# A fused encoder layer: x's first half in two pieces of 256 tokens, its sums by columns, and TensorE's waits left empty

## What was changed

The first half of x is loaded, squared, summed, rooted and spread in two pieces of 256 tokens. The sums are products with the squares as the stationary operand and one column of ones as the moving one, so that they come as one column for 128 tokens; root and reciprocal work on 2 columns, a diagonal matrix and one product with ones spread the result over the partitions, and ScalarE copies it out of PSUM. The second piece is loaded behind ada[0] and w_kv[0]. `keep_busy` and the folds are gone. The products of k = 0 are put in another order around the second piece's sums.

```diff
-            def x_load(half, q):
-                sp.dma_start(xt[:, half, 2 * q:2 * q + 2, :], x_t[half, q]).then_inc(x_in[4 * half + q], 16)
+            def first_load(piece):
+                for j in range(2):
+                    n = 2 * piece + j
+                    sp.dma_start(xt[:, 0, 4 * j:4 * j + 4, piece_of(piece)[1]],
+                                 x_t[n].rearrange("p (k t) -> p k t", k=4)).then_inc(x_in[n], 16)
+            def second_load(q):
+                sp.dma_start(xt[:, 1, 2 * q:2 * q + 2, :],
+                             x_t[4 + q].rearrange("p (k t) -> p k t", k=2)).then_inc(x_in[4 + q], 16)
...
             sp.dma_start(const("identity"), consts[:, 0:P]).then_inc(load, 16)
-            for q in range(4):
-                x_load(0, q)
+            first_load(0)
             for k in range(NK):
+                if k == 1:
+                    first_load(1)
                 if k == 3:
...
             for q in range(4):
-                x_load(1, q)
+                second_load(q)
             sp.wait_ge(shift_sum, 5)
...
-            def add_rows(b, first=False, last=False):
-                return pe.matmul(bank[7], ones[:, :], x_sq[:, b, :], start=first, stop=last)
+            def sum_piece(piece):
+                for b in (6, 7):
+                    take(b, x_std, piece + 1)
+                for j in range(2):
+                    pe.wait_ge(x_squared, 2 * piece + j + 1)
+                    for t in range(2):
+                        block = slice((2 * piece + t) * P, (2 * piece + t + 1) * P)
+                        for k in range(4 * j, 4 * j + 4):
+                            sums = pe.matmul(bank[6 + t][:, SUM:SUM + 1], x_sq[:, k, block], ones[:, 0:1],
+                                             start=(k == 0), stop=(k == NK - 1))
+                sums.then_inc(x_ssq, 1)
+            def spread_piece(piece):
+                tokens = piece_of(piece)[1]
+                take(7, x_set, piece + 1)
+                pe.wait_ge(x_diag, piece + 1)
+                pe.matmul(bank[7][:, tokens], ones[:, :], x_sq[:, 2, tokens], start=True, stop=True
+                          ).then_inc(x_spread, 1)
...
-            def keep_busy(n):
-                for _ in range(n):
-                    pe.matmul(bank[5][:, 0:P], ones[:, :], ones[:, :], start=True, stop=True)
-            keep_busy(8)
-            take(7, x_std, 1)
-            pe.wait_ge(x_summed, 1)
-            add_rows(0, first=True)
-            keep_busy(2)
-            pe.wait_ge(x_folded, 3)
-            add_rows(4)
-            pe.wait_ge(x_folded, 4)
-            add_rows(6, last=True).then_inc(x_ssq, 1)
-            keep_busy(6)
+            sum_piece(0)
             take(6, scale_done, 1)
...
-            early = [p for p in PROJ[:N_FIRST] if p[1] < HT // 2]
-            late = [p for p in PROJ[:N_FIRST] if p[1] >= HT // 2]
-            keep_busy(10)
-            for piece, projections in enumerate((early, late)):
+            spread_piece(0)
+            def first_products(piece, tiles):
                 pe.wait_ge(h_lo[0], piece + 1)
-                for kind, s, b in projections:
+                for kind, s, b in tiles:
                     take_for(kind, s, b)
...
                     three_products(bank[b], s, wk if kind == "K" else wv, 0)
+            first_products(0, PROJ[0:2])
+            sum_piece(1)
+            first_products(0, PROJ[4:5])
+            spread_piece(1)
+            first_products(0, PROJ[5:6])
+            first_products(1, PROJ[2:4])
+            first_products(1, PROJ[6:N_FIRST])
             for k in range(1, NK):
...
-                        take(7, x_std, 2)
-                        pe.wait_ge(x_summed, 4)
+                        take(7, x_std, 3)
+                        pe.wait_ge(x_summed, 3)
                         for t in range(HT):
...
-            def squares(half, q):
-                act.wait_ge(x_in[4 * half + q], 16)
-                if half:
-                    act.wait_ge(x_ssq, 1)
-                act.activation(x_sq[:, 2 * q:2 * q + 2, :], xt[:, half, 2 * q:2 * q + 2, :], ACT.Square
+            def first_squares(piece):
+                tokens = piece_of(piece)[1]
+                for j in range(2):
+                    act.wait_ge(x_in[2 * piece + j], 16)
+                    act.activation(x_sq[:, 4 * j:4 * j + 4, tokens], xt[:, 0, 4 * j:4 * j + 4, tokens], ACT.Square
+                                   ).then_inc(x_squared, 1)
+            def second_squares(q):
+                act.wait_ge(x_in[4 + q], 16)
+                act.wait_ge(x_spread, 2)
+                act.activation(x_sq[:, 2 * q:2 * q + 2, :], xt[:, 1, 2 * q:2 * q + 2, :], ACT.Square
                                ).then_inc(x_squared, 1)
-            def root(half):
-                act.wait_ge(x_ssq, half + 1)
-                act.wait_ge(setup_dve, 1)
-                act.activation(std_c if half else r_x[:, 0, :], bank[7][:, 0:HT] if half else bank[7], ACT.Sqrt,
-                               bias=eps, scale=1.0 / D).then_inc(x_std, 1)
+            def root(n, columns, sums):
+                act.wait_ge(x_ssq, n)
+                if n == 1:
+                    act.wait_ge(setup_dve, 1)
+                elif n == 3:
+                    act.wait_ge(x_diag, 2)
+                act.activation(std_c[:, columns], sums, ACT.Sqrt, bias=eps, scale=1.0 / D
+                               ).then_inc(x_std, 1)
+            def set_piece(piece):
+                tokens = piece_of(piece)[1]
+                act.wait_ge(x_spread, piece + 1)
+                act.activation(r_x[:, 0, tokens], bank[7][:, tokens], ACT.Copy).then_inc(x_set, 1)
...
-            for q in range(4):
-                squares(0, q)
-            root(0)
+            first_squares(0)
+            root(1, slice(0, 2), ps[3][:, :, SUM])
             act.wait_ge(silu_mm, 1)
             act.activation(silu_rows[:, :], ps[0][:, :, :].rearrange("p a c -> p (a c)"), ACT.Copy).then_inc(silu_set, 1)
+            set_piece(0)
             split_w(0)
             high_h(0, 0, 0)
-            high_h(0, 0, 1)
+            first_squares(1)
+            root(2, slice(2, 4), ps[3][:, :, SUM])
             second_half = {6: (0, 1), 7: (2, 3)}
...
             scale_column(1)
+            set_piece(1)
+            high_h(0, 0, 1)
             for k in range(NK):
...
-            for n in range(3):
+            for n in range(4):
                 less_turns(n)
-            for q in range(4):
-                if q == 1:
-                    less_turns(3)
-                    link(dve.tensor_scalar(ang_r, ang_r, PI_IN, -PI_IN, ALU.min, ALU.max))
-                elif q == 3:
-                    link(dve.tensor_scalar(ang_c, ang_r, np.pi / 2, None, ALU.add))
-                dve.wait_ge(x_squared, q + 1)
-                dve.tensor_tensor(x_sq[:, 2 * q, :], x_sq[:, 2 * q, :], x_sq[:, 2 * q + 1, :], ALU.add
-                                  ).then_inc(x_folded, 1)
-                if q == 1:
-                    dve.wait_ge(x_folded, 2)
-                    dve.tensor_tensor(x_sq[:, 0, :], x_sq[:, 0, :], x_sq[:, 2, :], ALU.add).then_inc(x_summed, 1)
+            link(dve.tensor_scalar(ang_r, ang_r, PI_IN, -PI_IN, ALU.min, ALU.max))
+            link(dve.tensor_scalar(ang_c, ang_r, np.pi / 2, None, ALU.add))
             link(dve.tensor_scalar(turn_part[:, :], ang_c, PI_IN, -2 * np.pi, ALU.is_gt, ALU.mult))
...
-            def inverse_root(half, piece=None):
-                tokens = piece_of(piece)[1]
-                dve.wait_ge(x_std, half + 1)
-                dve.reciprocal(r_x[:, half, tokens], r_x[:, half, tokens]).then_inc(x_rstd, 1)
+            def inverse_root(n, blocks):
+                width = blocks.stop - blocks.start
+                dve.wait_ge(x_std, n)
+                dve.reciprocal(rstd_c[:, blocks], std_c[:, blocks]).then_inc(x_rstd, 1)
+                dve.wait_ge(x_rstd, n)
+                dve.tensor_tensor(root_diag[:, blocks, :], const("identity").unsqueeze(1).broadcast_to([P, width, P]),
+                                  rstd_c[:, blocks].unsqueeze(2).broadcast_to([P, width, P]), ALU.mult
+                                  ).then_inc(x_diag, 1)
...
                 if k == 0:
-                    dve.wait_ge(*((x_set, 1) if half else (x_rstd, piece + 1)))
+                    dve.wait_ge(x_set, 3 if half else piece + 1)
                 tokens = piece_of(piece)[1]
...
                 dve.wait_ge(x_squared, 4 + q + 1)
-                dve.wait_ge(x_summed, q)
+                if q > 1:
+                    dve.wait_ge(x_summed, q - 1)
                 dve.tensor_tensor(x_sq[:, 0:2, :], x_sq[:, 0:2, :], x_sq[:, 2 * q:2 * q + 2, :], ALU.add
...
             dve.tensor_tensor(scale_bias, param("b_scale"), param("norm_gain"), ALU.mult).then_inc(column_step, 1)
-            inverse_root(0, 0)
+            inverse_root(1, slice(0, 2))
             dve.wait_ge(silu_set, 1)
...
             low_h(0, 0, 0)
-            inverse_root(0, 1)
```

(29 more changed lines are left out.)

## The program it belongs to

```python
mod = jax.nn.silu(c) @ w_ada + b_ada
shift, scale, gate = jnp.split(mod, 3, axis=-1)
h = _rmsnorm(x, norm_gain) * (1.0 + scale[:, None, :]) + shift[:, None, :]
proj = h @ w_in                      # q, k, v, gate of group A and of group B
...                                  # windowed attention A, differential attention B
y = jnp.concatenate([ya * jax.nn.silu(ga), yb * jax.nn.silu(gb)], axis=-1) @ w_out
return x + gate[:, None, :] * y
```

## The kernel as it stood

| | us |
|---|---|
| median of 3 runs (lowest, highest) | 229.46 (228.15, 233.22) |
| the profiled execution | 228.12 |
| its span, slowest core (core 6) | 226.2 |
| spans of the 8 cores | 222.3 to 226.2 |
| granted clock: cores 0, 1, 2, 4, 5 / 3, 7 / 6 | 1.000 / 0.985 / 0.975 |
| TensorE busy | 208.3 (92%) |
| VectorE busy | 155.1 (69%) |
| ScalarE busy | 96.3 (43%) |
| the chain that ended last, share of the span | PE 63%, DVE 19%, ACT 7%, DMA 4%, issue 4% |

### Profiler output for the unedited kernel

How to read it: one execution, slowest core, us unless ns; L and a number is a source line. 1 busy time by engine, 2 the same in 40 slices (tenths; PEclk the granted TensorE clock), 3 DMA queues, 4 the chain that set the end, 5 groups by cost and what they waited for, 6 DMA issues and landing times.

```text
span 226.2 us, 2751 instructions; the slowest of 8 cores (222.3 to 226.2 us)
## 1 busy us (share of the span) xinstructions
PE 208.3 (92%) x979; PEld 154.9 (68%) x979; DVE 155.1 (69%) x265; ACT 96.3 (43%) x179; POOL 77.7 (34%) x82
## 2 busy tenths in 40 slices
PE   0988859999889999999999999999998999999994
PEld 0948647776675799888888658645676667578763
DVE  2769999999898999996653213306777776568313
ACT  2365245845864553333321211207436536965100
POOL 0000000000000520999659857952208896400000
PEclk9999999999995599999999999999999999999998
DMA  2999999999900003000037319499991328800002
GB/s 56 292 325 334 325 332 340 324 327 306 314 20 0 0 3 93 0 0 3 0 119 254 94 56 272 190 244 293 339 363 57 93 71 189 347 0 0 0 3 93
DMA packets 8511, 36.59 MB, mean 162 GB/s; under 512 B 1201, under 2 KB 1841, under 8 KB 6706
## 3 DMA queue, kind: packets, MB, share of 16 engines
q1 hardware_dynamic: 8498, 36.42, 50.4%
HBM read 35.89 MB, written 0.52 MB: 161 GB/s over the span
## 4 chain that ended last, share of the span: by engine, by line
PE 63%; DVE 19%; ACT 7%; DMA 4%; issue 4%; SPq 1%; DVEq 0%; ACTq 0%
PE ps L414 8%; PE ps L416 8%; PE ps L415 8%; PE ps L586 7%; PE ps L662 6%; DMA xt<-in_x_t 4%; PE ps L495 3%; PE ps L576 3%; PE ps L615 3%; DVE wk L1100 2%; PE ps L520 2%; DVE wv L1100 2%; DVE h_a L1091 2%; PE ps L545 2%; DVE ada_raw L1065 2%
## 5 line engine op out<-in xcount | busy, mean ns | idle before, releaser
L1435 POOL TENSOR_TENSOR rot<-kn,tab_kb 128x256 f32<-128x256 f32 x8 | 7.0, 900 | 77.8 <-DVE kn L1172 77.8
L1450 POOL TENSOR_TENSOR gate_in<-gate_in,small 128x512 f32<-128x512 f32 x16 | 17.1, 1068 | 16.5 <-DMA gate_in<-in_w_gate 16.5
L1453 POOL TENSOR_TENSOR gate_row<-gate_row,gate_in 128x512 f32<-128x512 f32 x16 | 21.3, 1328 | 1.3
L414 PE MATMUL ps<-wk,h_a 128*128 128x512 f32 x32 | 13.3, 417 | 4.8 <-DVE wk L1100 2.9
L1158 DVE TENSOR_REDUCE stat<-sq 128x8 f32<-128x512 f32 (+1 forms) x7 | 4.7, 668 | 16.9 <-ACT sq L824 10.0
L1080 DVE SCALAR_TENSOR_TENSOR xt<-xt,small,r_x 128x512 f32<-128x512 f32 (+1 forms) x17 | 13.7, 813 | 1.6 <-ACT r_x L844 1.5
L414 PE MATMUL ps<-wv,h_a 128*128 128x512 f32 x32 | 14.1, 440 | 0.7 <-ACT r_x L844 0.7
L415 PE MATMUL ps<-wv,h_a 128*128 128x512 f32 x32 | 13.7, 427 | 0.0
L416 PE MATMUL ps<-wv,h_a 128*128 128x512 f32 x32 | 13.6, 426 | 0.0
L414 PE MATMUL ps<-wv,h_b 128*128 128x512 f32 x32 | 13.2, 413 | 0.0
L414 PE MATMUL ps<-wk,h_b 128*128 128x512 f32 x32 | 13.0, 408 | 0.0
(11 more groups left out here) (231 smaller groups left out, 573.6 us busy)
## 6 DMA issues: line engine op xcount, KB each, us to landing
xt<-in_x_t SPq DMA_DIRECT2D x8, 512.0 KB, 8.8
w_slot<-in_w_kv SPq DMA_DIRECT2D x8, 512.0 KB, 10.4
gate_in<-in_w_gate SPq DMA_DIRECT2D x16, 256.0 KB, 3.3
ada_raw<-in_ada SPq DMA_DIRECT2D x3, 1024.0 KB, 14.9
ada_more<-in_ada SPq DMA_DIRECT2D x2, 1024.0 KB, 14.7
ada_third<-in_ada SPq DMA_DIRECT2D x2, 1024.0 KB, 16.6
w_qb<-in_w_own SPq DMA_DIRECT2D x1, 2048.0 KB, 9.7
w_qa<-in_w_own SPq DMA_DIRECT2D x1, 2048.0 KB, 10.1
```

The source lines that it names most:

```text
L414: pe.matmul(o, h_of(slot, 0, k), w[:, k, 0, 0:n], start=(k == 0), stop=False)
L1450: pool.tensor_tensor(gate_in[:, n % 2, :], gate_in[:, n % 2, :], silu_c[:, n // 2:n // 2 + 1].broadcast_to([P, CW]), ALU.mult).then_inc(ga ...
L1453: pool.tensor_tensor(gate_row[:, half], gate_row[:, half], gate_in[:, n % 2, :], ALU.add).then_inc(gate_sum, 1)
```

## Timing with the edit

Change in run time: +4.2%.

| | before | changed |
|---|---|---|
| median, us | 229.01 | 239.27 |
| lowest, highest, us | 228.15, 233.22 | 236.91, 241.16 |
| profiled execution, us | 228.12 | 239.67 |
| its slowest core's span, us | 226.2 (core 6) | 237.8 (core 0) |
| spans of the 8 cores, us | 222.3 to 226.2 | 231.6 to 237.8 |

The ratio is 1.0423 with a 95% interval from 1.026 to 1.0586: slower, and outside the range of the forecast.

The account below looks back on a forecast made before the run. VectorE was taken to bound the kernel where the change acts, busy 9.57 of 10 us in the loop over k. The sum was 229.5 - 1.4 = 228.1 us, in a range from 224.5 to 232.

Parts of the forecast that it names:

- the sum of the work ahead of the loop: Before VectorE's loop: 3.5 us of reciprocals go; diagonals, spreads, copies come, about 0.5 us each; 4.8 us remain behind ada[1].
- What counts is when VectorE begins the loop: Start of VectorE's steady loop, at 28.05 us before, is what counts; it was to come 0.8 to 1.8 us sooner.
- The DMA binds, ada[1] lands at 21.5 to 22.5, the loop starts at 26.3 to 27.3: Ahead of VectorE's loop, at DMA share 1.00, ada[1] lands when it did; the loop starts 0.8 to 1.8 us sooner.
- The first low part can come 4 us sooner than 22.05: Ahead of the loop, the first low part comes about 4 us sooner, worth little by itself: TensorE only gets ahead.
- The rest of the loop passes the start on: After the loop's start, ScalarE takes the last w_kv piece at 58.80 without load wait; wkva_raw leaves room.
- The way to a slower kernel: Without unused matmuls the clock stays low until 30 us; k = 0 products take 9.7 us, not 4.8: about 232.5.

## Review

### Why the prediction was wrong

The forecast was 228.1 us, no measurable change; the changed kernel takes 239.27.

**The main cause.** The sums of squares of x's first half are now 16 products for each of two pieces, with the squares as weights and one column of ones. They take 6.83 us a piece on the slowest core at TensorE's lower rate, 13.65 us in all, where the three 512-column sums took 3.4 us (1.13 us each). TensorE loads new weights for every one of them: its 32 weight loads for the first piece's sums fill 6.95 us. Both pieces' sums stand on the chain that VectorE's loop waits for: 13.25 of the 32 us from 8 to 40 go to them. VectorE, which has ada[1] since 23.91 us, idles 8.79 us for the root of the second piece, and its loop begins at 37.93 instead of 28.05 us. The 9.9 us come out of the end nearly as they went in: 11.6 us more on the slowest core. With a quarter of these sums and nothing else changed, the loop began at 28.4 us on average instead of 36.8 (27.9 before the change); cutting the second piece's alone gave 30.9. The low rate is a factor in this: the same sums take 3.63 us a piece at the higher one.

**The step that failed** is the sum of the work ahead of the loop. It listed what is removed (two reciprocals of 1.75 us, the folds, the row sums) and what is added (two diagonals, two spreads, two copies), and did not list the 32 column sums at all: their time was put at nothing. Of the terms that it did list, at about half a microsecond each, the diagonals took 0.42 us, the copies 0.38 and the spreads 1.05 to 1.20. The row that prices the column sums was there. TensorE in the kernel before, on its slowest core, the three wide sums and then the modulation's 8 products with one moving column, recorded as 16:

```profile
12.45 1.13 PE L420 MATMUL ps<-x_sq,ones 128*128 128x512 f32 x2 [0.78 <-DVE x_sq L1038]
...
14.04 1.12 PE L420 MATMUL ps<-x_sq,ones 128*128 128x512 f32 x2
...
15.38 1.12 PE L420 MATMUL ps<-x_sq,ones 128*128 128x512 f32 x2 [0.21 <-DVE x_sq L1034]
...
17.68 1.84 PE L453 MATMUL ps<-small,ada_raw 128*128 128x1 f32 x16
```

That is 0.115 us a record, so the 32 records of a piece cost at least 3.7 us. With a quarter of the sums TensorE took the second piece's up at 19.77 us on the earliest core; 3.7 us from there, an estimate of 23.5 us, would already have put the second root behind the landing of ada[1]. The Trainium skill, "TensorE: Matmul & The Clock Gate", section "LDWEIGHTS (loading the stationary operand)", gives a weight load as columns over 1.2 in nanoseconds, by estimate 107 ns for 128 columns. The traces agree at the higher rate, 3.63 us for 32 or 0.113 us each, and not at the lower, 6.83 us or 0.213 us each, where the measured figure decides.

**"What counts is when VectorE begins the loop": right.** Over all kernels run, and all cores with a mean granted clock of 0.9 or more, the span is that start plus 195 to 200 us on all cores but one (202.1).

**"The DMA binds, ada[1] lands at 21.5 to 22.5, the loop starts at 26.3 to 27.3": right as a bound, and not the bound that held.** The DMA share of 1.00 was read from 40 to 50 us, inside the loop; on the slowest core of the kernel before it was 0.99 to 1.01 from 8 to 28 us too, so the reading holds. With a quarter of the sums VectorE on the earliest core waited 4.75 us for ada[1], took it up at 21.74, and began the loop at 26.85. With the unused matmuls put back as well, the loop began at 26.1 to 28.2 us on the eight cores. In the changed kernel ada[1] was there when VectorE came for it, and the wait that ended last was that for the sums.

**"The first low part can come 4 us sooner than 22.05": wrong in the same step.** On the slowest core it came at 23.51, behind sums that ended at 16.3 us and modulation products of 3.57 us; with a quarter of the sums it came at 16.5 to 20.6 us.

**The rest of the loop passes the start on: right.** The last w_kv piece and wkva_raw were again taken up without a wait for their loads. From the loop's start to the root of x's second half each core took 0.3 to 1.5 us more than before.

**The way to a slower kernel was named half.** The clock was to fall for want of the unused matmuls and to make the products of k = 0 late, 232.5 us. It was low: the changed kernel's products started 0.43 us apart, on every core (21 of them are 9.0 us, not 9.7). Yet with the unused matmuls taken out of the kernel before, nothing else changed, the ratio was 1.0058 (0.9983 to 1.0133) and the loop began 1.0 us later; and with them put back into the changed kernel it was still 1.042 (1.0123 to 1.0718), and the clock fell during the column sums on four of eight cores. The low rate acts on the column sums as a factor: 3.63 us a piece at the higher and 6.83 at the lower. On the four cores that kept the higher rate the loop still began at 30.8 to 32.0 us, 3.5 us late on average, and 4.3 us later than with a quarter of the sums at that rate (31.4 less 27.1); on the four others it began 6.4 us later again. These 3.5 and 6.4 us are not the sums' alone: the matmuls put back stand ahead of and behind the first sums and take time there themselves, 1.58 us between these sums and the modulation's products at the higher rate and 2.91 at the lower. No run had all cores at the higher rate with all sums in place, so how the loss divides between the number of sums and the rate stays an estimate: by these cores some 3.5 us of the 8.9 by which the loop came later, as a mean of eight cores, would remain at the higher rate.

**What stays open.** The slowest two cores lost a further 2.4 to 3.6 us behind the root of x's second half, against their own times before, with a granted clock of 0.93 in core 0 between 150 and 190 us, 1.00 in the same core before; no run takes this apart.

### What to carry to other kernels

Price every instruction that a change adds, the narrow ones first: a float32 product with one moving column and 128 columns of weights is recorded as two matmuls, and each took 0.11 us at the higher rate and 0.21 us at the lower, whatever little it computes. Turning the operands so that the output is narrow saves on the engines that read it (a reciprocal of 0.17 us here instead of 1.75), and pays with one weight load per chunk and block; count these against the wide form. If they stand ahead of a stretch that another engine waits for, they also have to be counted at the lower clock.

### What the runs showed of the hardware

A busy TensorE did not hold the clock through the column sums. On core 2 of the changed kernel its busy time was 4.65 of 5 us from 10 to 15 us and 4.63 from 15 to 20, and the granted clock was 0.97 and then 0.50. With the unused matmuls put back into the changed kernel it was busy all of the time on core 5, and the clock fell to 0.54 in the window behind; on four other cores of that execution it stayed at 1.00 through the same work. Core 5:

```profile
10.00:15.00 5.00, 5.00 (x39) 5.00 (x38) 1.13 (x5) 1.70 (x2) 0.00 (x0) 1.00 1.02 279
15.00:20.00 5.00, 5.00 (x28) 5.00 (x27) 1.82 (x4) 1.18 (x2) 0.00 (x0) 0.54 1.01 344
```

The column of the granted clock can read 1.00 where TensorE runs at its lower level. On core 0 of the changed kernel it does, from 20 to 30 us, while products of 512 columns start 0.42 to 0.43 us apart:

```profile
24.64 0.63 PE L424 MATMUL ps<-wk,h_a 128*128 128x512 f32 x1
25.07 0.63 PE L425 MATMUL ps<-wk,h_a 128*128 128x512 f32 x1
25.49 0.63 PE L423 MATMUL ps<-wk,h_a 128*128 128x512 f32 x1
```

```profile
20.00:25.00 5.00, 2.20 (x5) 1.35 (x6) 3.49 (x7) 3.71 (x6) 0.00 (x0) 1.00 0.97 339
25.00:30.00 5.00, 5.00 (x21) 4.55 (x20) 0.13 (x2) 0.00 (x0) 0.00 (x0) 1.00 0.99 306
```

On this core the rate had not been at its higher level before, as its first column sums, 6.83 us, show. On core 2, where it had been, the column reads 0.50 from 20 to 35 us with the same spacing. The spacing of equal products is the surer reading of the two. The Trainium skill, "TensorE: Matmul & The Clock Gate", section "What's actually happening", has the lower level as the default state; the traces agree, since in the kernel before the first 16 matmuls, of 128 columns each, take 3.75 us on core 6 and 16 of the same shape, from 9.48 us on, take 2.19.

In the changed kernel's loop the clock stood at 0.81 on all eight cores between 50 and 60 us, with TensorE busy 10.00 of 10 us and its products 0.26 instead of 0.23 us apart; the kernel before had 1.00 there with 9.4 to 9.6 busy. The busy time does not tell the two apart: with the unused matmuls put back into the changed kernel, cores 5 and 6 were busy 10.00 of 10 us from 50 to 60 too, at a granted clock of 1.00. The Trainium skill, "TensorE: Matmul & The Clock Gate", section "Seeing it yourself", speaks of a peak-current limit at 13/16, which is 0.8125; the trace has the figure, and no run here shows what sets it off.
